# A hybrid decoder layer on eight cores: the tail keys' values as strips of raw weights, the own tile last, two projections in column halves, and one projection moved ahead of the last keys

## The chip, the cores and the metric

The kernel runs as one program on the 8 NeuronCores of one Trainium2 chip, without communication between the cores. Its time is the device time of the slowest core in microseconds. Cores 0 to 3 form one die, 4 to 7 the other. An execution has a span (first to last instruction of a core) and a little around it.

## The reference, cut to what matters

The layer has 16 meta tokens ahead of 512 tokens, T = 528 positions, and a model width of 1024. All data is float32.

```python
hn = rms_norm(h_res, norm_mix_gain)
q, k, v = part(0), part(1), part(2)          # hn @ w_in, 16 heads of 64
fg = part(3) + b_forget                      # forget gate, one column a head
glu_in = part(4) + b_glu                     # 2048 columns
gate_attn, gate_conv = sigmoid(part(5)), sigmoid(part(6))
a = forgetting_attention(q, k, v, fg) @ w_attn_out
u = glu_in[..., :D_CONV] * sigmoid(glu_in[..., D_CONV:])
c = causal_depthwise_conv(u, conv_dw_w, conv_dw_b)      # 31 taps
c = silu(layer_norm(c, gain, bias)) @ w_conv_out + b_conv_out
h_res = h_res + (gate_attn * a + gate_conv * c) @ w_out
hn = rms_norm(h_res, norm_mlp_gain)
h_res = h_res + square(relu(hn @ w_mlp_up)) @ w_mlp_down
y = rms_norm(h_res, final_norm_gain)[:, N_META:]
```

Attention is causal softmax over `q.k / 8` plus a difference of the forget gates' running log sums.

## The kernel before, in words

**Tiling.** Each core owns 64 tokens and computes everything for them. For those it needs queries, gates, GLU inputs (with a halo of 30 earlier tokens) and the MLP. Keys, values and the forget gate are needed for all 528 positions, and every core computes them all. The positions come as four tiles of 128 rows, `x_rows`, and a tail of 16 (528 = 4 x 128 + 16). The tail's rows stand behind the halo and the own tokens in one more tile, `xo` (the own tile, `OWN_TILE`, 110 rows).

**Two kinds of matmul.** What serves the own 64 tokens alone runs as plain fp32 (`native_unit`, line 1003; `glu_step`, line 1025): the 64 tokens are stationary, a weight chunk of 512 columns moves, two chunks side by side in two halves of the array's columns; a matmul of this kind leaves two records in the trace. The halo's part of `glu_step` (line 1039) uses four strips of 32 rows instead. Values and keys (`value_tile`, `keys`) run in the faster fp32r form, in three passes of a high and a low part: ScalarE copies a raw weight piece to its high part (`hi_until`, line 509), VectorE subtracts it to get the low part (`lo_until`, line 709), in the memory of the raw piece. The activations `hn_hi` and `hn_lo` are split the same way (`high_x`, `low_x`). The tail's rows have a stationary tile of their own, `hn_tail`, with high and low part side by side in 48 columns. So `value_tile` for tile 4 takes two passes, four matmuls a piece, and ScalarE and VectorE add both parts at the end (`keep_values`).

**Weights.** All weights are cut into 144 pieces of 512 KB, numbered in the order of `PIECE_AT` (lines 81 to 124): values' pieces 0 and 1, eight of Q, values' piece 2 (number 10), 16 of GLU, values' piece 3 (number 27), keys 0 to 4, gates GA and GC, the second half of the values, convolution output CO, keys 5 to 7, attention output AO, mixing output WO, and the MLP. SP issues their loads strictly in that order (`load`, line 411). There are 28 slots, and others are added as rooms come free (`MORE_SLOTS`, line 160): ten after `keys(7)`. A load waits until the count `piece_used` has passed the slot's former piece.

**Order of work.** Each engine's program is written out by hand; nothing is planned or scheduled by a tool. TensorE's (from line 1133): transposes of the five tiles (`turn_x`) mixed with the first value tiles; Q; GLU; the forget gate; then heads in pairs 0 to 3: keys, scores, transposed probabilities (`turn_probs`), sums (`attend`); GA, GC and the second half of the values; matmuls for mean and variance of the convolution's layer norm (lines 1189, 1192); CO; the heads 4 to 7 with pieces of CO and AO between them; AO, WO and the MLP. GpSimd multiplies the convolution's taps in 32 steps (line 478) and VectorE adds each (`add_taps`, line 765) between its steps for the heads. `keep_out` (line 760) copies a pair's sums from bank 7 to `att` and counts `att_s`.

**Around the mixing.** After AO, ScalarE copies its rows in two halves (line 675), TensorE turns them (line 1222), VectorE gates and adds them (lines 898, 901), then comes WO, whose rows VectorE adds to the residual in two halves (line 908), TensorE turns them (line 1230), and VectorE scales them for the MLP (line 911).

## Time and profile before

| | us |
|---|---|
| median of 3 runs | 298.21 |
| the three runs | 289.79, 298.21, 298.46 |
| the profiled execution | 289.73 |
| its span, slowest core (3) | 287.7 |
| spans of the eight cores | 282.7 to 287.7 |
| TensorE busy, core 3 | 266.1 (93%) |
| VectorE, ScalarE, GpSimd busy | 103.8, 76.3, 59.4 |
| DMA | 79.40 MB, mean 276 GB/s |

The page and the answers of the trace give times from the start of the span. PE is TensorE, DVE VectorE, ACT ScalarE, POOL GpSimd, SP the engine that issues the weight loads; a q behind a name is that engine's sequencer. L420 is line 420 of the kernel. A row of the order of time holds the start, the duration, engine, line, operation, what it writes and reads, and in brackets how long the engine stood idle before it and what ended that. PEclk is the granted TensorE clock as a share of 2.4 GHz.

### The profile page before, as it was taken

How to read it: one execution, taken by the hardware profiler on the slowest of the kernel's cores; microseconds unless marked ns; L12 is line 12 of the kernel's file. 1: busy time of each engine (PE TensorE's matmuls, PEld its weight loads, DVE VectorE, ACT ScalarE, POOL GpSimd, SP SyncE). 2: the span in 40 equal slices, each digit the busy share in tenths (PEclk: the TensorE clock that was granted, in tenths of full speed). 3: DMA queues.
4: the chain of work that ended last, by engine and by line, in shares of the span. 5: the costliest groups of instructions: out<-in, count | busy, mean ns of one | idle time of the engine just before them, and what ended most of it. 6: DMA issues, size and time to landing. Idle time of an engine off the chain costs nothing.

```text
span 287.7 us, 3847 instructions; the slowest of 8 cores (282.7 to 287.7 us)
## 1 busy us (share of the span) xinstructions
PE 266.1 (93%) x1570; PEld 160.7 (56%) x1570; DVE 103.8 (36%) x157; ACT 76.3 (27%) x121; POOL 59.4 (21%) x58
## 2 busy tenths in 40 slices
PE   5679999999999999999999999999799999999771
PEld 1668555225898999743777579975333333333220
DVE  0793100011869799866546403222411001000001
ACT  2782101013543543241055303223000011000202
POOL 2002000000474797999300000000000000000000
PEclk9979999999999999999999999999999999999997
DMA  6999999999999982279995588229999999999951
GB/s 166 306 340 329 327 350 316 321 341 325 340 336 344 305 299 77 75 237 310 346 330 165 187 257 287 75 86 261 325 341 342 350 342 298 314 353 332 346 219 36
DMA packets 22383, 79.40 MB, mean 276 GB/s; under 512 B 2542, under 2 KB 2926, under 8 KB 22367
## 3 DMA queue, kind: packets, MB, share of 16 engines
q1 hardware_dynamic: 22203, 78.90, 83.7%
q8 instruction: 12, 0.20, 0.3%
q10 hardware_dynamic: 164, 0.27, 0.3%
q14 instruction: 4, 0.03, 0.1%
HBM read 78.90 MB, written 0.26 MB: 275 GB/s over the span
## 4 chain that ended last, share of the span: by engine, by line
PE 84%; DMA 10%; DVE 2%; ACT 1%; issue 1%; SPq 1%; DVEq 0%
PE ps L1020 30%; PE ps L992 19%; PE ps L1087 17%; DMA raw_hi<-weights 6%; PE ps L1034 5%; DMA raw<-weights 3%; PE ps L1039 3%; PE ps L1105 2%; PE ps L1129 2%; PE ps L1120 2%; PE ps L971 1%; PE ps L1062 1%; PE ps L959 1%; PE ps L1102 1%; PE ps L1050 1%
## 5 line engine op out<-in xcount | busy, mean ns | idle before, releaser
L478 POOL TENSOR_TENSOR early<-u,prm 128x496 f32<-128x496 f32 x24 | 39.0, 1652 | 47.0 <-DVE u L813 37.6
L714 DVE TENSOR_TENSOR w_lo<-raw,w_hi 128x1024 fp32r<-128x1024 f32 x16 | 23.1, 1446 | 36.1 <-ACT w_hi L516 36.1
L1020 PE MATMUL ps<-raw,cv 128*64 128x512 f32 x128 | 32.0, 594 | 0.3 <-DVE cv L911 0.3
L992 PE MATMUL ps<-w_hi,hn_hi 128*128 128x512 f32 x64 | 26.5, 415 | 1.9 <-DVE hn_lo L730 1.9
L1087 PE MATMUL ps<-hn_hi,w_hi 128*128 128x264 f32 x128 | 26.9, 291 | 0.7 <-ACT k_sb L568 0.7
L1087 PE MATMUL ps<-hn_hi,w_lo 128*128 128x264 f32 x128 | 26.1, 285 | 0.0
L1087 PE MATMUL ps<-hn_lo,w_hi 128*128 128x264 f32 x128 | 26.0, 285 | 0.0
L992 PE MATMUL ps<-w_hi,hn_lo 128*128 128x512 f32 x64 | 25.6, 400 | 0.0
L992 PE MATMUL ps<-w_lo,hn_hi 128*128 128x512 f32 x64 | 25.5, 398 | 0.0
L516 ACT ACTIVATE w_hi<-raw 128x1024 fp32r<-128x1024 f32 x16 | 16.8, 1050 | 25.9 <-DMA raw<-weights 16.6
L1020 PE MATMUL ps<-raw,xs 128*64 128x512 f32 x96 | 21.6, 595 | 0.0
L918 DVE TENSOR_TENSOR f_own<-relu 128x512 f32<-128x512 f32 x4 | 2.8, 692 | 51.6 <-ACT relu L688 51.6
L1087 PEld LDWEIGHTS ps<-hn_hi,w_hi 128*128 128x128 f32 x128 | 20.0, 188 | 2.1 <-ACT k_sb L568 0.9
L1020 PEld LDWEIGHTS ps<-raw,cv 128*64 128x64 f32 x128 | 10.4, 137 | 17.2 <-issue 17.2
L1087 PEld LDWEIGHTS ps<-hn_hi,w_lo 128*128 128x128 f32 x128 | 19.8, 189 | 0.0
L1087 PEld LDWEIGHTS ps<-hn_lo,w_hi 128*128 128x128 f32 x128 | 19.8, 188 | 0.0
L770 DVE TENSOR_REDUCE cv<-early 128x16 f32<-128x496 f32 x24 | 15.7, 663 | 7.1 <-POOL early L478 6.9
L501 POOL TENSOR_TENSOR early<-h_rows,early 128x248 f32<-128x248 f32 x1 | 0.7, 712 | 84.8 <-DVE h_rows L928 84.8
L992 PEld LDWEIGHTS ps<-w_hi,hn_hi 128*128 128x128 f32 x64 | 12.2, 190 | 6.9 <-issue 3.7
L1020 PE MATMUL ps<-raw,early 128*64 128x512 f32 x60 | 14.5, 597 | 0.9 <-DVE early L901 0.9
L1020 PE MATMUL ps<-raw_extra,f_own 128*64 128x512 f32 x48 | 11.3, 601 | 3.6 <-DMA raw_extra<-weights 2.0
L1034 PE MATMUL ps<-raw,xs 128*64 128x512 f32 x64 | 14.6, 598 | 0.0
(179 smaller groups left out, 354.0 us busy)
## 6 DMA issues: line engine op xcount, KB each, us to landing
raw<-weights SPq DMA_DIRECT2D x118, 512.0 KB, 18.1
raw_extra<-weights SPq DMA_DIRECT2D x16, 512.0 KB, 16.9
x_rows<-x_all SPq DMA_DIRECT2D x4, 512.0 KB, 9.0
raw_hi<-weights SPq DMA_DIRECT2D x4, 512.0 KB, 17.5
raw_conv<-weights SPq DMA_DIRECT2D x2, 512.0 KB, 13.1
raw_own<-weights SPq DMA_DIRECT2D x2, 512.0 KB, 12.5
raw_q<-weights SPq DMA_DIRECT2D x1, 512.0 KB, 19.1
raw_pt<-weights SPq DMA_DIRECT2D x1, 512.0 KB, 18.5
```

Of the source, the lines that this page charges most:

```text
L478: nc.gpsimd.tensor_tensor(products[PRODUCT_AT[i]], windows, taps, ALU.mult).then_inc(conv_mult, 1)
L516: A(hi_of(s), raw_of(s), ACT.Copy).then_inc(split_hi, 1)
L714: V.tensor_tensor(lo_of(s), raw_of(s), hi_of(s).bitcast(F32), ALU.subtract).then_inc(split_lo, 1)
L770: V.tensor_reduce(cv[:, m, part_ * CONV_TOKENS:(part_ + 1) * CONV_TOKENS], products[PRODUCT_AT[i]], AX_X, ALU.add).then_inc(conv_sum, 1)
L992: last = mm(out_, a, b, start=k == 0 and j == 0, stop=k == KT - 1 and j == len(passes) - 1)
L1020: last = mm(ps[f * OWN:(f + 1) * OWN, bank, :], st[:, k, :], raw_of(s)[:, kk * CHUNK:(kk + 1) * CHUNK], start=start and n == 0 and kk == 0 ...
L1034: mm(ps[f * OWN:(f + 1) * OWN, BANK["gates" if c >= 2 else "values"], :], xs[:, k, HALO:], raw_of(s)[:, cols], start=k == 0, stop=k == KT - 1)
L1039: last = mm(ps[c * HALO_ROWS:(c + 1) * HALO_ROWS, HALO_BANK, :], xs[:, k, 0:HALO_ROWS], raw_of(s)[:, cols], start=k == 0, stop=k == KT - 1)
L1087: last = mm(k_ps[:, half], w, a[:, k, half], start=k == 0 and j == 0, stop=k == KT - 1 and j == 2)
L1105: last = mm(s_ps[:, half], q_sb[:, p, :], k_sb[:, p % K_BUFS, half], start=False, stop=True)
L1120: last = nc.tensor.transpose(turned_p[:, cols], probs[:, cols], ident[:, :])
L1129: last = mm(o_ps[h * HD:(h + 1) * HD, :], vals[:, t, cols], pt[:, t, h * OWN:(h + 1) * OWN], start=t == 0, stop=t == NKT - 1)
```

## The change

**Tail values.** `hn_tail` and its passes are gone. The own tile's copy `xs` is 16 columns wider and holds the tail tokens in fp32; `value_tail` multiplies them with the raw weights, 256 columns in each of four 32-row strips (two halves of k, two halves of the columns). The two parts in k are added in `keep_values`, by halves. Since the low part overwrites the raw piece, `lo_until` waits for `tail_done` first; for the first two pieces the low part has a room of its own (`lo_first`).

**Order of the tiles.** `X_ORDER` puts the own tile last: its load, norm, transposes and splits come after the four key tiles, and value piece 0 is loaded behind the first key tile.

**Halves.** AO and WO run through `halves_unit`: 256 columns a matmul, two banks, and in the last step the first half of the columns is finished first (`ao_half`, `wo_half`), so that the copy or addition of it can begin.

**CO.** All four steps of CO come ahead of `keys(5)`, its last two pieces ahead of the keys' in the order of loads, and ScalarE copies its rows at head 5 instead of 7.

**Bank of GC.** GC goes to bank 7 (before 6, now the tail's), with a wait for `att_s` 4 ahead of it.

```diff
@@ order of pieces, banks
-V_LAST = ((2, 3, 0, 1, 4), (0, 1, 2, 3, 4))
+V_LAST = ((2, 3, 0, 1), (0, 1, 2, 3))
+X_ORDER = (1, 2, 3, 4, OWN_TILE)
-_add_unit(CO, 0, 3)
+_add_unit(CO)
 for _p in range(5, PAIRS):
     _add(("k", _p), [0])
-_add_unit(CO, 3)
-BANK = {Q: 7, "gates": 1, "values": 0, GA: 0, GC: 6, CO: 0, AO: 2}
+BANK = {Q: 7, "gates": 1, "values": 0, GA: 0, GC: 7, CO: 0}
+AO_BANKS, WO_BANKS = (2, 3), (4, 7)
+        def tail_sum(kk, h):
+            row = 32 * (2 * kk + h)
+            return ps[row:row + TAIL, V_BANK + NKT - 1, 0:CHUNK // 2]
@@ SP
-            sp.dma_start(xo, x_own).then_inc(x_in[OWN_TILE], 16)
             for i in range(1, X_TILES):
                 sp.dma_start(x_tile(i), x_all[(i - 1) * P:i * P, :]).then_inc(x_in[i], 16)
-                if i == 2:
+                if i == 1:
                     load(0)
-            for s in range(1, 6):
+            load(1)
+            sp.dma_start(xo, x_own).then_inc(x_in[OWN_TILE], 16)
+            for s in range(2, 6):
                 load(s)
@@ ScalarE
             root(0)
+            hi_until(1)
             root(1)
+            high_x(0)
             root(2)
-            high_x(0)
-            hi_until(1)
             high_x(1)
+            hi_until(2)
             root(3)
             high_x(2)
-            hi_until(2)
...
-                if p == 7:
+                keep_probs(p)
+                if p == 5:
                     copy_rows(CO, last_of(CO), 0.5)
-                keep_probs(p)
...
-            act.wait_ge(piece_used, last_of(AO) + 1)
+            act.wait_ge(ao_half, 1)
             for j in range(2):
+                if j:
+                    act.wait_ge(piece_used, last_of(AO) + 1)
+                A(y_rows[:, 0, j * CHUNK // 2:(j + 1) * CHUNK // 2], ps[:, AO_BANKS[j], 0:CHUNK // 2], ACT.Copy, scale=0.5
+                  ).then_inc(a_copied, 1)
@@ VectorE
+                    if s in TAIL_FIRST:
+                        dve.wait_ge(tail_done, TAIL_FIRST.index(s) + 1)
                     V.tensor_tensor(lo_of(s), raw_of(s), hi_of(s).bitcast(F32), ALU.subtract).then_inc(split_lo, 1)
...
                 if p < 2:
                     lo_until(splits_to("k", p + 3))
-                if p == 2:
-                    lo_until(splits_to("v", 1, 0))
                 add_taps(4)
...
-            dve.wait_ge(piece_used, last_of(WO) + 1)
+            dve.wait_ge(wo_half, 1)
             for j in range(2):
+                if j:
+                    dve.wait_ge(piece_used, last_of(WO) + 1)
+                V.tensor_tensor(h_rows[:, cols], ps[:, WO_BANKS[j], 0:CHUNK // 2], x_late[:, cols], ALU.add).then_inc(h_ready, 1)
@@ TensorE
+            def value_tail(v, i):
+                s = PIECE_AT[("v", v), i]
+                wait_landed(pe, s)
+                for kk in range(2):
+                    for h in range(2):
+                        row = 32 * (2 * kk + h)
+                        first = kk * CHUNK + h * CHUNK // 2
+                        last = mm(tail_sum(kk, h), xs[:, 2 * i + kk, XO:], raw_of(s)[:, first:first + CHUNK // 2],
+                                  start=i == 0, stop=i == PER_CHUNK - 1)
+                last.then_inc(tail_done if s in TAIL_FIRST else piece_used, 1)
...
+            def halves_unit(unit, st, banks, first=0, end=PER_CHUNK, half_done=None):
...
+                    final = n == PER_CHUNK - 1
+                    for a, b_ in itertools.product(range(2), range(2)):
+                        j, kk = (a, b_) if final else (b_, a)
+                        k, cols = 2 * i + kk, slice(kk * CHUNK + j * CHUNK // 2, kk * CHUNK + (j + 1) * CHUNK // 2)
                         for f, s in enumerate(pieces):
+                            last = mm(ps[f * OWN:(f + 1) * OWN, banks[j], 0:CHUNK // 2], st[:, k, :], raw_of(s)[:, cols],
+                                      start=n == 0 and kk == 0, stop=final and kk == 1)
+                            if j == 1 and kk == 1:
                                 last.then_inc(piece_used, 1)
+                        if final and j == 0 and kk == 1:
+                            last.then_inc(half_done, 1)
...
-            for i in range(3):
-                turn_x(i)
+            turn_x(0)
+            turn_x(1)
             pe.wait_ge(gain_copied, 1)
             value_tile(0, 0, 0)
-            turn_x(3)
+            turn_x(2)
             value_tile(0, 0, 1)
             value_tile(0, 1, 0)
+            value_tile(0, 1, 1)
+            turn_x(3)
+            value_tile(0, 0, 2)
+            value_tile(0, 1, 2)
             turn_x(4)
-            value_tile(0, 1, 1)
+            value_tile(0, 0, 3)
+            value_tile(0, 1, 3)
             pe.wait_ge(own_kept, 1)
-            for t in range(2, NKT):
-                for i in range(2):
-                    value_tile(0, i, t)
+            pe.wait_ge(x_lo, X_TILES)
+            for i in range(3):
+                value_tail(0, i)
             native_unit(Q, ...)
...
             for i in range(PER_CHUNK):
+                if i == 3:
+                    value_tail(0, 3)
                 glu_step(i)
...
             attend(3)
+            value_tail(1, 0)
+            value_tail(1, 1)
+            pe.wait_ge(att_s, 4)
             native_unit(GC, xs[:, :, HALO:XO], BANK[GC], 0, 2)
             turn_rows(GA)
+            value_tail(1, 2)
+            value_tail(1, 3)
             native_unit(GC, xs[:, :, HALO:XO], BANK[GC], 2)
...
-            native_unit(CO, cv, BANK[CO], 0, 3)
+            native_unit(CO, cv, BANK[CO])
             keys(5)
...
             attend(5)
-            native_unit(CO, cv, BANK[CO], 3)
+            halves_unit(AO, att, AO_BANKS, 0, 1)
             turn_probs(6)
             scores(7)
             attend(6)
-            native_unit(AO, att, BANK[AO], 0, 2)
+            halves_unit(AO, att, AO_BANKS, 1, 2)
             turn_probs(7)
-            native_unit(AO, att, BANK[AO], 2, 3)
+            halves_unit(AO, att, AO_BANKS, 2, 3)
             attend(7)
             turn_rows(CO)
-            native_unit(AO, att, BANK[AO], 3)
+            halves_unit(AO, att, AO_BANKS, 3, half_done=ao_half)
...
-            native_unit(WO, mix, WO_BANK)
+            halves_unit(WO, mix, WO_BANKS, half_done=wo_half)
```

## Rows read from the trace of the kernel before

**Rows 1.** The page, section 4: shares of the chain by engine.
```profile
PE 84%; DMA 10%; DVE 2%; ACT 1%; issue 1%; SPq 1%; DVEq 0%
```

**Rows 2.** The chain in order of time, core 3: start, duration, what.
```profile
183.78 6.05 PE ps L1087 x48
...
216.45 13.95 PE ps L1020 x64
...
230.40 0.60 PE ps L1050 x4
...
261.39 17.66 DMA raw_hi<-weights
...
279.18 1.96 PE ps L1020 x8
```

**Rows 3.** Windows of core 3: busy time of each engine, PEclk, DMA share, GB/s.
```profile
185.00:190.00 5.00, 5.00 (x43) 5.00 (x42) 0.40 (x1) 0.12 (x1) 0.00 (x0) 1.00 0.00 0
```

**Rows 4.** SP's own queue in order of time, core 3: start, duration, issue.
```profile
190.24 5.64 SPq L420 DMA_DIRECT2D raw_extra<-weights  x8
```

**Rows 5.** TensorE in order of time, core 3: the tail tiles ahead of Q.
```profile
31.08 0.39 PE L992 MATMUL ps<-w_hi,hn_tail 128*48 128x512 f32 x1
...
32.70 0.39 PE L992 MATMUL ps<-w_lo,hn_tail 128*48 128x512 f32 x1
```

**Rows 6.** The chain again: the halo's strips, and one `attend`.
```profile
50.84 1.85 PE ps L1039 x16
...
191.52 0.73 PE ps L1129 x20
```

**Rows 7.** TensorE in order of time, core 3: first value matmul.
```profile
16.54 0.47 PE L992 MATMUL ps<-w_hi,hn_hi 128*128 128x512 f32 x1 [1.85 <-DVE hn_lo L730]
```

**Rows 8.** Loads issued around 14 us, core 3: durations, starts, landing.
```profile
L420 SPq DMA_DIRECT2D raw<-weights x2: 1052/1052/1052, 13.4 to 14.5; - x2
...
DMA to landing us min/median/max: 17.0/17.1/17.2
```

**Rows 9.** The chain again: GC, variance, head 7, stops at the mixing.
```profile
128.36 3.44 PE ps L1020 x16
...
149.80 0.17 PE ps L1192 x2
...
192.25 1.72 PE ps L1020 x8
...
194.93 0.89 PE ps L1105 x4
...
205.66 0.39 ACT y_rows L675
...
214.86 0.44 DVE h_rows L908
```

**Rows 10.** VectorE in order of time, core 3: scalings, splits, a copy.
```profile
104.60 4.31 DVE L758 TENSOR_SCALAR probs<-probs,small 128x528 f32<-128x528 f32 x1
...
115.79 2.62 DVE L714 TENSOR_TENSOR w_lo<-raw,w_hi 128x1024 fp32r<-128x1024 f32 x1
...
133.71 0.22 DVE L763 COPY early<-ps 128x64 f32<-128x64 f32 x1
...
154.68 1.22 DVE L714 TENSOR_TENSOR w_lo<-raw,w_hi 128x1024 fp32r<-128x1024 f32 x1
...
197.67 0.50 DVE L758 TENSOR_SCALAR probs<-probs,small 128x528 f32<-128x528 f32 x1
```

**Rows 11.** GpSimd in order of time, core 3: products of taps.
```profile
115.53 4.24 POOL L478 TENSOR_TENSOR early<-u,prm 128x496 f32<-128x496 f32 x2
...
121.20 2.96 POOL L478 TENSOR_TENSOR early<-u,prm 128x496 f32<-128x496 f32 x2
```

**Rows 12.** Windows of core 3: columns as in group 3.
```profile
17.40:20.80 3.40, 3.40 (x14) 2.96 (x13) 3.36 (x5) 2.54 (x5) 0.00 (x0) 0.52 0.98 349
```

**Rows 13.** TensorE in order of time, core 7: first value matmul.
```profile
15.44 0.47 PE L992 MATMUL ps<-w_hi,hn_hi 128*128 128x512 f32 x1 [1.51 <-DVE hn_lo L730]
```

More of the change, by code:

```diff
@@ L143, in splits_to @@
     return SPLITS.index(PIECE_AT[(what, c), i]) + 1
+V_PIECES = [PIECE_AT[("v", v), i] for v in range(2) for i in range(PER_CHUNK)]
+TAIL_FIRST = V_PIECES[2:]
 RAW = 28
@@ L253, in build @@
         pt = sb("pt", [P, NKT, P])
+        with same_room() as first:
+            lo_first = [first("lo_first0", [P, PIECE], F32R)]
         y_rows = sb("y_rows", [P, 2, CHUNK])
@@ L265, in build @@
             gain_row, ones_row = first("gain_row", [1, D]), first("ones_row", [1, P])
+        with same_room() as first:
+            lo_first.append(first("lo_first1", [P, PIECE], F32R))
         u = sb("u", [P, KT, XO])
         ug = sb("ug", [P, KT, XO])
-        xs = sb("xs", [P, KT, XO])
-        hn_tail = sb("hn_tail", [P, KT, F_LO + TAIL], F32R)
+        xs = sb("xs", [P, KT, XO + TAIL])
         with same_room() as first:
@@ L555, in keep_values @@
                     t = V_LAST[v][order]
[L556 removed]
+                    act.wait_ge(v_done, (NKT - 2) * v + order + 1)
                     if v:
@@ L736, in keep_values @@
                     t = V_LAST[v][order]
-                    dve.wait_ge(v_done, (NKT - 1) * v + order + 1)
+                    if order == 1:
+                        dve.wait_ge(v_done, (NKT - 2) * v + order + 1)
+                    else:
+                        dve.wait_ge(piece_used, PIECE_AT[("v", v), PER_CHUNK - 1] + 1)
                     if v:
@@ L980, in value_tile @@
                 if v == 0 and i == 0:
-                    pe.wait_ge(x_lo, X_TILES if n == TAIL else t + 2)
+                    pe.wait_ge(x_lo, t + 1)
                 for kk in range(2):
@@ L985, in value_tile @@
                     rows = slice(t * P, t * P + n)
-                    if n == TAIL:
-                        passes = ((hn_tail[:, k, :], whi), (hn_tail[:, k, :], wlo))
-                    else:
-                        passes = ((hn_hi[:, k, rows], whi), (hn_lo[:, k, rows], whi), (hn_hi[:, k, rows], wlo))
-                    for j, (a, b) in enumerate(passes):
-                        out_ = ps[0:F_LO + TAIL if n == TAIL else n, V_BANK + t, :]
-                        last = mm(out_, a, b, start=k == 0 and j == 0, stop=k == KT - 1 and j == len(passes) - 1)
@@ L993, in value_tile @@
-                if t == NKT - 1:
-                    last.then_inc(piece_used, 1)
-                elif i == PER_CHUNK - 1:
-                    last.then_inc(v_done, 1)
-            def values(v, i, tiles=range(NKT)):
-                for t in tiles:
-                    value_tile(v, i, t)
-            def native_unit(unit, st, bank, first=0, end=PER_CHUNK, start=True, stop=True):
+                    for j, (a, b) in enumerate(((hn_hi, whi), (hn_lo, whi), (hn_hi, wlo))):
+                        last = mm(ps[:, V_BANK + t, :], a[:, k, rows], b, start=k == 0 and j == 0, stop=k == KT - 1 and j == 2)
@@ new lines, in value_tile, with values @@
+                return last
+            def values(v, i, tiles=range(NKT - 1)):
+                for t in tiles:
+                    last = value_tile(v, i, t)
+                    if t == (V_LAST[v][-1] if i == PER_CHUNK - 1 else NKT - 2):
+                        last.then_inc(piece_used, 1)
+                    elif i == PER_CHUNK - 1:
+                        last.then_inc(v_done, 1)
+            def value_tail(v, i):
+                s = PIECE_AT[("v", v), i]
+                wait_landed(pe, s)
+                for kk in range(2):
+                    for h in range(2):
+                        row = 32 * (2 * kk + h)
[3 more added lines that the diff above has]
+                last.then_inc(tail_done if s in TAIL_FIRST else piece_used, 1)
@@ new lines, in native_unit @@
+            def native_unit(unit, st, bank, first=0, end=PER_CHUNK, start=True, stop=True):
+                what, b = unit
+                for n in range(first, end):
+                    i = ROW_ORDER[what][n]
+                    pieces = [PIECE_AT[(what, 2 * b + f), i] for f in range(2)]
+                    for s in pieces:
+                        wait_landed(pe, s)
+                    if unit == ("up", 0):
+                        pe.wait_ge(h_scaled, n // 2 + 1)
+                    for kk in range(2):
+                        k = 2 * i + kk
+                        for f, s in enumerate(pieces):
+                            last = mm(ps[f * OWN:(f + 1) * OWN, bank, :], st[:, k, :], raw_of(s)[:, kk * CHUNK:(kk + 1) * CHUNK],
+                                      start=start and n == 0 and kk == 0, stop=stop and n == PER_CHUNK - 1 and kk == 1)
+                            if kk == 1:
+                                last.then_inc(piece_used, 1)
@@ L1033, in glu_step @@
                         f = c % 2
-                        mm(ps[f * OWN:(f + 1) * OWN, BANK["gates" if c >= 2 else "values"], :], xs[:, k, HALO:], raw_of(s)[:, cols],
+                        mm(ps[f * OWN:(f + 1) * OWN, BANK["gates" if c >= 2 else "values"], :], xs[:, k, HALO:XO], raw_of(s)[:, cols],
                            start=k == 0, stop=k == KT - 1)
@@ L1074, in keys @@
                 if p in (0, 5):
-                    both = 3 + 1 if p else 2
+                    both = 4 + 1 if p else 2
                     pe.wait_ge(v_by_act, both)
@@ L1184, in _ @@
             turn_rows(GC)
-            values(1, 0, range(2, NKT))
+            values(1, 0, range(2, NKT - 1))
             pe.wait_ge(summed, 1)
```

109 lines of the change are left out of this document (52 added, 57 removed).

## The prediction, made before the changed kernel had run

> **What bounds the kernel now.** I read the page's chain first. TensorE holds 84% of it and DMA 10% [rows 1], so the question is where DMA takes over. The chain in order of time, on core 3, the slowest, answers it: late in the MLP one transfer of weights, issued at 261.39 us and landing 17.66 later, sets the start of the last eight matmul records [rows 2]. The windows show a queue that moves 0 GB/s from 185 to 190 us [rows 3], and SP's rows where the gap ends: the burst of `raw_extra` loads is issued at 190.24 us [rows 4], just after `keys(7)` ends at 183.78 + 6.05 = 189.83 us [rows 2]. By the order of pieces in the code, piece 91 is the first that waits for those keys, so 53 of the 144 pieces are issued behind them, the last landing at 279.05 us. That is 89.2 us for 53 pieces, 1.68 each. The end is therefore the time at which `keys(7)` ends plus the pieces still to come times 1.68 us. TensorE alone would be earlier: from 216.45 us eight MLP units (two take 13.95) cost 56 us, four turns 2.4 and one stop for relu and square 1.4, which is 276.2, against 279.18 + 1.96 = 281.14 seen [rows 2]. It waits about 4.9 us for weights in that stretch.
>
> So each step has two prices: what it moves the end of `keys(7)` by, and what lies behind that and is hidden by those 4.9 us.
>
> **The tail's matmuls.** A tail tile is four 512-column matmuls in a rhythm of 0.23 us (eight from 31.08 to 32.70 [rows 5]), 0.93 us; there are eight such tiles, 7.4 us. In their place stand eight times four fp32 matmuls of 256 columns in four 32-row strips. The nearest row is the halo's strips: 16 records (8 matmuls) of 512 columns in 1.85 us; four of half the width scale to 0.46. The lower end is `attend`, 20 records of 64 columns in 0.73, so 0.29 for eight [rows 6]. I take 0.5 us; ends 0.3 and 0.93 (no gain).
>
> **The start.** The first value tile waited 1.85 us for a tile's low part [rows 7], which now comes ahead of the own tile's work. But `value_tail(0, 2)` stands ahead of Q and needs piece 10, wanted only at 40 us before. By count it is the second of two loads issued from 13.4 to 14.5 us and landing 17.0 to 17.2 later [rows 8]: 31.6 us. With 0.5 for the strips Q starts at 32.1; before, it followed the last tail matmul at 32.70 [rows 5] by 0.3, at 33.0. That is -0.9, whatever else the reordered start gains; ends 0 and -1.5. It includes two tail tiles and three strips. Behind Q the tail tiles of pieces 2 and 3 go (-1.9) and one block of strips comes (+0.5): -1.4. Its piece 27 lies 17 pieces behind piece 10, at 1.68 us each about 60.2 us; TensorE asks for it 1 to 2 us later, an estimate, no wait.
>
> **The new wait.** The gate unit GC moves from bank 6 to bank 7, where `attend(3)` has its sums, so TensorE now waits for VectorE's copy of them (`att_s` 4). VectorE copies behind 29 tap sums that follow GpSimd's products: `attend(3)` ended at 128.36 [rows 9], the copy at 133.71 + 0.22 = 133.93 us [rows 10], 5.57 later, and nobody on TensorE waited. Queued behind the new wait are GC, the turns, the second half's values and so everything up to `keys(7)`. What shortens it: two blocks of strips go first (1.0), and VectorE's split of piece (v1, 0) leaves the loop over heads. It took 2.62 us at 115.79 [rows 10], and GpSimd needed 4.24 us for two products instead of 2.96 [rows 11], so the copy comes 1.28 earlier. Wait: 5.57 - 1.0 - 1.28 = 3.3 us. Ends: 1.9, if all 2.62 of the split comes back, and 4.6, if nothing does.
>
> While TensorE stands still its clock may fall. On core 3 it was granted 0.52 from 17.4 to 20.8 us, the lower level of 1.2 GHz [rows 12], after the stretch of 1.85 us of idle time [rows 7]: 1.7 us lost. Core 7 idled 1.51 us there and went on at the quick rhythm, 0.47 for its first matmul [rows 13]. I take half, 0.9 us; ends 0 and 1.7. The Trainium skill ("TensorE: Matmul & The Clock Gate", section "HAM oscillation — how this bites in real kernels") says that waits between bursts of matmuls put the array back to half rate, so that the next burst starts cold. By it the term would be 1.7 us and the sum 0.8 higher.
>
> **The second half of the values.** Four tail tiles go (-3.7), strips ahead of the wait (+1.0) and behind it (+1.0) come. But cover goes too: `values(1, 2)` shrinks from 28 matmuls to 24, 5.6 us. From the variance matmul at 149.80 [rows 9] the chain through silu to the low part of (v1, 3) ends at 154.68 + 1.22 = 155.90 [rows 10], 5.9 after the matmul's end less its own 0.17; TensorE would be there after 5.7. A new wait of 0.2 us.
>
> **Convolution output.** Its last step (1.72 us [rows 9]) comes ahead of `keys(5)` and so of `keys(7)`: +1.75 with its entry. Its two pieces move ahead in the queue as well, and by the slot order 51 instead of 53 pieces wait behind `keys(7)`. The queue is empty there [rows 3], so the two land in its gap: -3.4 us. Ends: 0 and -3.4; the 0 would need the gap to close, so I take -3.4. ScalarE's copy of the rows moves from head 7 to head 5, behind probabilities already turned; nobody waits.
>
> With one step less between `attend(6)` and `turn_probs(7)`, TensorE arrives 0.73 + 1.72 = 2.45 us after the scores. These end at 194.93 + 0.89 = 195.82 [rows 9], and probabilities were ready at 197.67 + 0.50 = 198.17 [rows 10], 2.35 later. No wait, by 0.1.
>
> **Halves.** With two banks ScalarE copies the first half of AO, and VectorE adds the first half of WO, while TensorE does the second. That takes a copy of 0.39 us and an addition of 0.44 with their starts off the chain [rows 9], about 1.1 us. The units pay with twice the matmuls of half the width: 32 records take 7.0 us [rows 2], 64 at the strips' 0.116 each [rows 6] take 7.4, 0.4 more per unit. The net 0.3 us lies behind `keys(7)`, inside the 4.9 us of waiting for weights: I cost it at nothing. Without that cover it is -0.3 (ends -1.1 and +0.8).
>
> **Sum.** End of `keys(7)`: -0.9 - 1.4 + 1.0 + 3.3 + 0.9 - 3.7 + 1.0 + 0.2 + 1.75 = +2.2. Fewer pieces: -3.4. Together -1.2 us on the profiled execution's 289.7 (span 287.7 and 2.0 around it): 288.5 us. The runs shown have a median of 298.21, 1.029 times that execution; for such a median the forecast is 288.5 x 1.029 = 297.0 us, which I give. Its own range is 285.5 to 291.5 by the profile, from the ends above taken together, or 294 to 300 by the median.
>
> **The rivals.**
> *The wait is not there.* If VectorE's copy comes by the time the strips are done, 3.3 and 0.9 go: 284.3 us (292.6 by the median). For it: a core's chains of GpSimd and TensorE both move with the start. Against: VectorE's order is unchanged and GpSimd's rhythm too [rows 10, 11].
>
> *The copy comes later still (slower than before).* VectorE and GpSimd collided once: a scaling that takes 0.50 us late in the kernel took 4.31 at 104.60 [rows 10]. Heads shifted against the products could put another such stop in front of the copy: 3.8 us on TensorE's path, 292.3 (300.9). It makes the kernel slower than before from where the copy comes 1.2 us later than forecast. For it: the row. Against: one such stop in the four heads.
>
> *The two pieces come no earlier.* If the gap before `keys(7)` closes, the 3.4 are lost: 291.9 (300.4). The 0 GB/s speaks against it.
>
> **Chances.** Forecast 0.57, no wait 0.16, later copy 0.15, no earlier pieces 0.12. A difference of 2% is about what a measurement of this kernel can tell from no change: under 283.9 or over 295.5 by the profile. The forecast gives 0.04 to the faster side, the no-wait case two thirds of its own (0.11) where strips and start go well too; of the two slower cases a third (0.09) lies beyond, where they meet with the full clock loss. Faster 0.15, within 2% 0.76, slower 0.09. The range has to hold the profiled execution's level and the median's: 285.0 to 300.5.
>
> **What would show it.** Right: a TensorE wait of about 3 us behind `attend(3)`, released by VectorE's copy into `att`; a wait for piece 10 ahead of Q; `keys(7)` ending near 192 us and the last weights landing 86 us later; AO's and WO's copies beside TensorE, with the wait for weights at the end unchanged. Wrong: no wait at GC, strips far from 0.5 us a block, or TensorE busy to the end of the MLP, in which case the halves count after all.

## The result, and the profile after

The changed kernel took 295.0 us, the median of four runs (294.03 to 296.15). Four runs of the kernel before on the same chip gave 289.79, 289.99, 298.21 and 298.46. Some executions of any version, the two at 298 among them, are longer because two or more cores are granted a lower TensorE clock over much of their time; everything below compares executions, and cores, where that is not so. That makes the change 1.8% slower: the ratio is 1.0178, with an interval of 1.0112 to 1.0243, clear of no change but not of the 2% that the prediction called its measure. The forecast was 288.5 us at this level, 1.2 us faster, and the number given for it, 297.0, scaled that to the median of the runs shown. Both the sign and the size at this level were wrong. The stated range, 285.0 to 300.5, holds 295.0 only because it also had to hold the median's level; the range by the profile, 285.5 to 291.5, does not hold the profiled 294.68.

The profiled execution has a span of 292.7 us where the one before had 287.7. The spans and mean clocks of its cores:

```profile
core 0: 286.9 us, clock 0.990
core 1: 290.3 us, clock 0.992
core 2: 285.5 us, clock 0.996
core 3: 289.0 us, clock 0.992
core 4: 285.2 us, clock 0.997
core 5: 291.9 us, clock 0.983
core 6: 289.7 us, clock 0.985
core 7: 292.7 us, clock 0.976
```

The slowest core is now core 7, not core 3, and the longer spans go with the lower clocks: 285.2 us at 0.997, 292.7 us at 0.976. The chain of the whole kernel, here that of core 7, has moved in part from TensorE to its neighbours ([rows 1], of core 3, gave TensorE 84%, VectorE 2% and GpSimd nothing):

```profile
PE 61%; DMA 12%; POOL 8%; DVE 8%; SPq 4%; ACT 2%; issue 2%; DVEq 0%; ACTq 0%
```

The chain of waits of core 7 in order of time (start, duration, what) shows where:

```profile
13.62 18.19 DMA raw<-weights
32.48 8.71 PE ps L1053 x32
...
125.09 7.29 POOL early L496 x5
...
133.26 6.33 PE ps L1053 x16
...
191.22 6.05 PE ps L1144 x48
...
220.93 13.95 PE ps L1053 x64
...
265.62 18.18 DMA raw_extra<-weights
283.94 1.96 PE ps L1053 x8
```

Two new waits stand in it. Q starts behind the landing of piece 10, and GC behind GpSimd's last products of taps, through VectorE's sums and its copy. Everything from `keys(7)` on, which ends at 191.22 + 6.05 = 197.27 us, has the old form [rows 2]: TensorE through the MLP, then one transfer of weights, then the last eight records. On TensorE itself, in order of time (idle time and its releaser in brackets), core 7 shows

```profile
28.98 1.06 PE L1036 MATMUL ps<-raw,xs 128*16 128x256 f32 x16
31.85 0.62 PE L1036 MATMUL ps<-raw,xs 128*16 128x256 f32 x8 [1.82 <-DMA raw<-weights]
32.41 8.78 PE L1053 MATMUL ps<-raw,xs 128*64 128x512 f32 x32
...
128.36 1.06 PE L1036 MATMUL ps<-raw,xs 128*16 128x256 f32 x16
133.26 6.33 PE L1053 MATMUL ps<-raw,xs 128*64 128x512 f32 x16 [3.84 <-DVE early L791]
```

and core 4 of the same execution shows

```profile
127.26 1.06 PE L1036 MATMUL ps<-raw,xs 128*16 128x256 f32 x16
131.28 3.65 PE L1053 MATMUL ps<-raw,xs 128*64 128x512 f32 x16 [2.96 <-DVE early L791]
```

The two blocks of strips take 1.06 us together, as forecast. Then TensorE stands still, 3.84 us on the one core and 2.96 on the other, for VectorE's copy. And then the same 16 records take 6.33 us on core 7 and 3.65 us on core 4. Q, 32 records, took 8.78 us on core 7 behind its wait of 1.82 and 7.09 on all other cores. The windows of both cores (busy time and count of TensorE, weight load, VectorE, ScalarE and GpSimd; granted clock; DMA share; GB/s) say why:

```profile
core 4: us, PE busy (x) PEld busy (x) DVE busy (x) ACT busy (x) POOL busy (x), PEclk, DMA share, GB/s
...
131.00:134.00 3.00, 2.72 (x14) 1.01 (x16) 3.00 (x4) 0.00 (x0) 3.00 (x2) 1.00 0.90 292
134.00:138.00 4.00, 4.00 (x34) 1.47 (x32) 2.96 (x4) 0.60 (x1) 1.78 (x2) 1.00 1.04 293
...
core 7: us, PE busy (x) PEld busy (x) DVE busy (x) ACT busy (x) POOL busy (x), PEclk, DMA share, GB/s
...
131.00:134.00 3.00, 0.74 (x2) 0.30 (x4) 2.23 (x4) 0.00 (x0) 3.00 (x3) 0.64 0.97 315
134.00:138.00 4.00, 4.00 (x12) 1.16 (x10) 4.00 (x4) 0.00 (x0) 2.26 (x2) 0.50 0.75 283
```

After the wait core 7 was granted 0.50, the level of 1.2 GHz, over at least four microseconds; core 4 kept 1.00. All eight cores side by side, in us, with `keys(7)` and the end of the last matmuls against the same core before:

| core | wait at GC | 16 records of GC | end of keys(7) | against before | end of the last matmuls | against before |
|---|---|---|---|---|---|---|
| 0 | 2.96 | 5.33 | 193.81 | +5.0 | 280.13 | +0.3 |
| 1 | 3.03 | 5.24 | 194.96 | +7.5 | 283.47 | +7.3 |
| 2 | 2.99 | 3.65 | 192.26 | +3.0 | 278.66 | -0.1 |
| 3 | 3.01 | 3.65 | 193.14 | +3.3 | 282.25 | +1.1 |
| 4 | 2.96 | 3.65 | 192.61 | +3.3 | 278.39 | -2.4 |
| 5 | 3.67 | 6.37 | 197.36 | +9.8 | 285.12 | +7.4 |
| 6 | 3.67 | 6.52 | 196.08 | +8.3 | 282.90 | +5.1 |
| 7 | 3.84 | 6.33 | 197.27 | +9.5 | 285.88 | +6.1 |

The stretch from `keys(7)` to the end shrank from 90.5 us (mean of eight cores) to 87.4, by 3.1. So two quantities describe the change: the end of `keys(7)` came 3.0 to 9.8 us later, and 3.1 us came back behind it.

Three details complete the reading. SP's queue and the window beside it show that the empty queue before `keys(7)` is still there, and that the transfers of weights set off again when its keys are done, as in [rows 3, 4]:

```profile
181.83 15.79 SPq L438 DMA_DIRECT2D raw<-weights  x3
197.67 3.63 SPq L438 DMA_DIRECT2D raw_extra<-weights  x5
...
192.00:197.00 5.00, 5.00 (x44) 5.00 (x43) 0.66 (x2) 0.10 (x2) 0.00 (x0) 1.00 0.00 0
```

And VectorE on core 7 shows what the copy stood behind, sums that themselves wait 0.77 us each for a product of GpSimd's:

```profile
132.41 0.67 DVE L798 TENSOR_REDUCE cv<-early 128x16 f32<-128x496 f32 x1 [0.77 <-POOL early L496]
132.99 0.21 DVE L791 COPY early<-ps 128x64 f32<-128x64 f32 x1
```

### The profile page after: what moved, and what is told of

Same layout as the page of the kernel before. It is cut to its first block, busy times and chain, and to the rows that moved or that the text cites. A ratio compares the mean times of both kernels' runs of the same rounds, so it can differ in the third digit from the quotient of the medians.

```text
span 292.7 us, 4045 instructions; the slowest of 8 cores (285.2 to 292.7 us)
## 1 busy us (share of the span) xinstructions
PE 266.3 (91%) x1666; PEld 162.8 (56%) x1666; DVE 103.3 (35%) x158; ACT 76.9 (26%) x122; POOL 58.6 (20%) x57
## 4 chain that ended last, share of the span: by engine, by line
PE 61%; DMA 12%; POOL 8%; DVE 8%; SPq 4%; ACT 2%; issue 2%; DVEq 0%; ACTq 0%
PE ps L1053 24%; PE ps L1144 10%; PE ps L1016 8%; DMA raw<-weights 6%; DMA raw_extra<-weights 6%; POOL early L496 6%; PE ps L1075 5%; PE ps L1091 5%; DVE w_lo L737 3%; SPq L438 3%; PE ps L1096 3%; POOL y_rows L496 2%; PE ps L1000 1%; PE ps L1162 1%; PE ps L1186 1%
## 5 line engine op out<-in xcount | busy, mean ns | idle before, releaser
L1053 PE MATMUL ps<-raw,cv 128*64 128x512 f32 x136 | 33.5, 594 | 0.0
L1053 PE MATMUL ps<-raw,xs 128*64 128x512 f32 x96 | 26.0, 696 | 3.8 <-DVE early L791 3.8
L1053 PEld LDWEIGHTS ps<-raw,cv 128*64 128x64 f32 x136 | 11.2, 137 | 18.4 <-issue 18.4
L1016 PE MATMUL ps<-w_lo,hn_hi 128*128 128x512 f32 x48 | 18.9, 395 | 0.0
L1053 PEld LDWEIGHTS ps<-raw,xs 128*64 128x64 f32 x96 | 7.5, 159 | 19.5 <-issue 15.2
L1053 PE MATMUL ps<-raw_extra,f_own 128*64 128x512 f32 x56 | 13.1, 600 | 3.7 <-DMA raw_extra<-weights 2.1
L1075 PE MATMUL ps<-raw,early 128*64 128x256 f32 x120 | 14.8, 381 | 0.6 <-DVE early L927 0.6
```

What stands on the lines that cost most here:

```text
L1016: last = mm(ps[:, V_BANK + t, :], a[:, k, rows], b, start=k == 0 and j == 0, stop=k == KT - 1 and j == 2)
L1053: last = mm(ps[f * OWN:(f + 1) * OWN, bank, :], st[:, k, :], raw_of(s)[:, kk * CHUNK:(kk + 1) * CHUNK], start=start and n == 0 and kk == 0 ...
L1075: last = mm(ps[f * OWN:(f + 1) * OWN, banks[j], 0:CHUNK // 2], st[:, k, :], raw_of(s)[:, cols], start=n == 0 and kk == 0, stop=final and k ...
```

## The experiments

Two theories stood after the result. **Idle and clock**: the loss is GC's wait for the bank that `attend(3)` used, plus the clock that falls during such a stop, on some cores and not on others; the slowest core is one of those. **Other work**: the strips, the earlier convolution step or the halves cost more than forecast, or the fallen clock only happens to coincide with the wait. Experiments 1 to 4 ran on one chip, 5 to 8 on a second, 9 to 11 on a third, each with its own runs of the kernel before. Those on the second chip (296.94 to 298.97 us) do not compare, so experiments 5 to 8 are read by their traces and against each other; a time there set beside one of another chip is good to about 2 us only, since the same kernel took 287.04 us in experiment 4 and 289.36 in experiment 9.

**1. The changed kernel once more.** No edit.

> The changed kernel unaltered, as the measure for the others on this chip. Both theories expect its 294 to 296 us again, 1 to 2% above the kernel before, with the wait of 3.0 to 3.8 us ahead of GC on every core, and GC's first 16 records at 5.3 to 6.4 us on some cores and 3.6 on others.

Measured: 293.85, 294.13 and 294.77 us, against 289.69 and 289.88 of the kernel before on this chip. The waits at GC are 2.89 to 3.82 us on all cores; the 16 records take 3.65 us on cores 4 and 6 and 5.04 to 6.64 on the other six. Cores 0, 2 and 6 also had Q at the lower clock, 8.65 to 8.78 us. So the waits are fixed, and which cores lose clock behind them is not: in the first profile cores 2, 3 and 4 kept it.

**2. GC in bank 5, so that nobody waits for the copy.**

```diff
-BANK = {Q: 7, "gates": 1, "values": 0, GA: 0, GC: 7, CO: 0}
+BANK = {Q: 7, "gates": 1, "values": 0, GA: 0, GC: 5, CO: 0}
...
             value_tail(1, 1)
-            pe.wait_ge(att_s, 4)
             native_unit(GC, xs[:, :, HALO:XO], BANK[GC], 0, 2)
```

> The changed kernel with GC's sums in bank 5, which nobody uses at that time, and so without the wait for the copy of head pair 3's sums. Theory (the wait at GC and the lowered clock behind it are the loss): GC starts 3 to 3.8 us earlier on every core and runs at 3.6 us for 16 records; keys(7) ends 4 us earlier on cores whose clock held and 6 to 7 earlier on the others; the time is 288 to 290.5 us, at or below the kernel before. Rival 1 (the copy is waited for anyway, at the mean's matmul): the wait only moves, 293 us or more. Rival 2 (the start is the loss: piece 10 and a low clock in Q): 294 to 295 us, and keys(7) moves by less than 1 us.

Measured: 287.71 to 289.01 us in four runs, median 288.85. TensorE on core 0:

```profile
128.46 1.06 PE L1036 MATMUL ps<-raw,xs 128*16 128x256 f32 x16
129.44 3.65 PE L1053 MATMUL ps<-raw,xs 128*64 128x512 f32 x16
```

The 16 records take 3.65 us on every core, and `keys(7)` ends at 188.8 to 191.5 us. One bank number takes back 5 us of time, with all other parts of the change still in, and brings the median 0.9 us below the two runs of the kernel before. The theory of the strips, the step or the halves falls as the cause of the loss. The start's wait is still there on six cores, with its price on this one:

```profile
31.95 0.62 PE L1036 MATMUL ps<-raw,xs 128*16 128x256 f32 x8 [2.24 <-DMA raw<-weights]
32.51 8.78 PE L1053 MATMUL ps<-raw,xs 128*64 128x512 f32 x32
```

**3. The wait stays, but TensorE is kept busy in it.** Fourteen matmuls into bank 5, whose result nobody reads, stand ahead of the wait.

```diff
             value_tail(1, 1)
+            for _ in range(14):
+                mm(ps[:, 5, :], hn_hi[:, 0, 0:P], hn_hi[:, 1, 0:CHUNK], start=True, stop=True)
             pe.wait_ge(att_s, 4)
```

> The changed kernel with 14 further matmuls of 512 columns (a product that nobody reads, into bank 5) ahead of the wait at GC, 3.0 us of work inside a wait of 3.0 to 3.8. Theory (TensorE's standing still lowers its clock): GC starts when it did, the 16 records take 3.6 us on every core instead of up to 6.4, and the time is 2 to 3 us below that of the changed kernel, 292 to 293. Rival (the clock falls for a reason outside the core's own idleness): the 16 records stay at 5 to 6.4 us on some cores and the time stays within 0.5 us of the changed kernel's.

Measured: 291.37, 293.6 and 294.11 us. TensorE on core 6:

```profile
128.32 3.49 PE L1245 MATMUL ps<-hn_hi 128*128 128x512 f32 x14
132.32 3.65 PE L1053 MATMUL ps<-raw,xs 128*64 128x512 f32 x16 [0.51 <-DVE early L791]
```

On all eight cores the 16 records take 3.65 us, none the 5.04 to 6.64 of six cores in experiment 1; at most 0.64 us of the wait is left idle. GC starts no earlier than in the changed kernel (131.1 to 133.3 us against 130.8 to 133.3), so what is gone is the clock's price alone. So it is TensorE's standing still, and not the time of the wait or what other engines do in it, that lowers the clock. The gain in time is 0 to 3 us in these three runs; the traces separate it more clearly than the times, since `keys(7)` ends at 192.4 to 194.7 us where experiment 1 had 194.1 to 196.8.

**4. Bank 5, and piece 10's strips moved into Q.** Piece 10 is then asked for behind three quarters of Q.

```diff
-            for i in range(3):
+            for i in range(2):
                 value_tail(0, i)
-            native_unit(Q, xs[:, :, HALO:XO], BANK[Q])
+            native_unit(Q, xs[:, :, HALO:XO], BANK[Q], 0, 3)
+            value_tail(0, 2)
+            native_unit(Q, xs[:, :, HALO:XO], BANK[Q], 3)
```

> GC's sums in bank 5 without the wait, and the strips of piece (v0, 2) after three of Q's four steps instead of ahead of Q. Theory: on top of what bank 5 alone gives, Q starts at 30 to 31 us on every core instead of 31.7 to 34.1, with no wait for piece 10, so keys(7) ends another 1.5 to 3 us earlier and the time is 286 to 288.5 us. Rival (what is gained ahead of the heads is waited for again at the next landed piece or at a split): the time is that of bank 5 alone within 0.5 us.

Measured: 286.33 to 287.63 us in four runs, median 287.04, 1.8 below experiment 2 and 2.7 below the kernel before. Q starts at 30.4 to 31.6 us instead of 32.2 to 34.2, and it takes 7.80 us on all cores, 7.09 plus the strips: no core loses clock there. `keys(7)` ends at 188.6 to 190.3, by the means of eight cores 0.9 us earlier than in experiment 2, where 1.5 to 3 was expected. Of the 1.8 us by which Q starts earlier, 0.7 are strips that now run inside it. And the rival was right in part: the strips of the next piece, number 27, now wait for it on five cores, 0.34 to 1.50 us, which no core did before or in experiment 2. Core 4:

```profile
62.26 0.62 PE L1036 MATMUL ps<-raw,xs 128*16 128x256 f32 x8 [1.50 <-DMA raw<-weights]
```

**5. Experiment 4, with AO and WO in whole rows again.** One bank each, copied and added after the last matmul, as before.

```diff
-            halves_unit(AO, att, AO_BANKS, 3, half_done=ao_half)
+            native_unit(AO, att, BANK[AO], 3)
...
-            halves_unit(WO, mix, WO_BANKS, half_done=wo_half)
+            native_unit(WO, mix, 3)
```

> The version with both repairs (GC in bank 5, strips of piece 10 within Q), but AO and WO in whole 512-column matmuls with one bank each, as in the kernel before. Theory (the end is set by the last weights, 86 to 88 us after keys(7), so what happens between the two is hidden): the MLP starts 0.3 to 1.3 us later after keys(7), TensorE waits that much less for weights, and the time is that of the repaired version within 0.5 us (287.0). Rival (TensorE's path sets the end on some cores): 0.5 to 1.3 us slower, 287.6 to 288.4.

Measured: 287.65 us in the one run to compare. It lies between the two theories and comes from another chip than the 287.04, so the traces have to decide. The chain of core 0 from the mixing projection on:

```profile
205.31 7.11 PE ps L1053 x32
214.03 13.95 PE ps L1053 x64
...
256.71 17.84 DMA raw_extra<-weights
```

and the same core with halves (experiment 9, whose `keys(7)` ends at 189.31 us where this one's ends at 189.12):

```profile
204.89 7.15 PE ps L1075 x64
212.99 13.95 PE ps L1053 x64
...
255.12 18.80 DMA raw_extra<-weights
```

From the end of `keys(7)` the MLP starts 24.91 us later in whole rows and 23.68 later in halves: the halves save 1.2 us there. Then the chain turns to the last transfer. From the end of `keys(7)` to that of the last matmuls it is 87.5 us without halves on core 0 and 86.7 with them. By the means of eight cores it is 87.46 without, and 87.45 (experiment 4) and 88.41 (experiment 9) with them, so no saving shows, within the 1 us by which two profiles of one kernel differ. TensorE's rows say where it went: its stops for weights behind 225 us add up to 1.0 us a core without halves and 2.0 with them (experiment 4). On cores 1, 2 and 6 TensorE has no such stop without halves; there the halves could count, but these are not the slowest cores.

**6. The convolution output's last step and its two pieces behind `keys(7)` again**, on top of experiment 4; the ring's order and ScalarE's copy go with it.

```diff
-_add_unit(CO)
+_add_unit(CO, 0, 3)
 for _p in range(5, PAIRS):
     _add(("k", _p), [0])
+_add_unit(CO, 3)
...
-            native_unit(CO, cv, BANK[CO])
+            native_unit(CO, cv, BANK[CO], 0, 3)
...
             attend(5)
-            halves_unit(AO, att, AO_BANKS, 0, 1)
+            native_unit(CO, cv, BANK[CO], 3)
...
             attend(6)
-            halves_unit(AO, att, AO_BANKS, 1, 2)
+            halves_unit(AO, att, AO_BANKS, 0, 2)
```

> The version with both repairs, but CO's last step and its two pieces behind keys(7) again, as in the kernel before. Theory (53 instead of 51 pieces wait behind keys(7), 1.68 us each): keys(7) ends 1.7 us earlier, the last eight matmuls stand 3.4 us further behind it (90 to 91 us instead of 86.5 to 88.5), and the time is 1.7 us longer than the repaired version's, near 288.7. Rival (the pieces' place in the queue does nothing, only TensorE's order counts): keys(7) ends 1.7 us earlier and so does everything, 285.5.

Measured: 288.46 to 290.71 us, median 289.59; experiment 5, on the same chip, had 287.65. `keys(7)` ends 2.1 us earlier than in experiment 4 by the means of eight cores (186.4 to 187.5), 0.4 of which was there at the end of `attend(3)`, and the stretch behind it lasts 90.99 us, 3.5 more than the 87.45 of experiment 4. Experiment 5, with the step and the pieces in front, gives the same differences on this chip, 2.1 and 3.5. Against experiment 9's 88.41 the second would be 2.6. Both terms of the forecast are borne out in size, the pieces' within that 1 us: a step costs 1.7 us ahead of `keys(7)`, and its two pieces give about 3.5 back behind it. The rule for the end holds for an edit of either sign.

**7. VectorE copies `attend(3)` ahead of the last tap sums**, in the changed kernel with its bank 7 and its wait.

```diff
-            add_taps(3)
             keep_out(3)
+            add_taps(3)
             lo_until(splits_to("v", 1, 1))
```

> The changed kernel with GC still in bank 7 and its wait, but VectorE copies head pair 3's sums ahead of its last three tap sums instead of behind them. Theory (the wait is VectorE's order: three sums at GpSimd's 1.46 us are 4.4 us, more than the 2.9 to 3.8 of the wait): no wait or under 0.3 us, no lowered clock in GC, time as with bank 5 alone, 287.7 to 289.5. Rival (VectorE is behind as a whole, so the copy stays late): a wait of 2 us or more stays and the time is above 291.

Measured: 288.78 and 289.47 us. In the profiled execution cores 2 to 5 can be read; on core 3, VectorE and then TensorE:

```profile
130.82 0.22 DVE L791 COPY early<-ps 128x64 f32<-128x64 f32 x1 [0.66 <-PE ps L1186]
130.97 0.67 DVE L798 TENSOR_REDUCE cv<-early 128x16 f32<-128x496 f32 x1
...
130.70 1.06 PE L1036 MATMUL ps<-raw,xs 128*16 128x256 f32 x16
131.69 3.65 PE L1053 MATMUL ps<-raw,xs 128*64 128x512 f32 x16
```

The copy now waits for TensorE, not the other way round, GC follows the strips at once, and the records take 3.65 us on these four cores. The wait was VectorE's order of work, and changing that order is worth about as much as changing the bank, 5 us by times of different chips.

**8. One step of AO and its two pieces ahead of `keys(5)` too**, on top of experiment 4, with AO in whole rows.

```diff
 _add_unit(CO)
+_add_unit(AO, 0, 1)
...
             native_unit(CO, cv, BANK[CO])
+            native_unit(AO, att, BANK[AO], 0, 1)
```

> The version with both repairs, and AO's first step with its two pieces ahead of keys(5) as well (AO in whole matmuls in bank 1, the CO rows turned into bank 0 while the last probabilities are copied). Theory (each two pieces used ahead of keys(7) take 3.4 us off what comes behind it and cost 1.7 us of TensorE ahead of it, as long as the queue stands empty there): keys(7) ends 1.7 us later, the last matmuls follow it 83 to 85 us later, and the time is 1 to 1.7 us below the repaired version, 285.4 to 286. Rival (the gap is used up by CO's two pieces, or TensorE becomes the bound at the end): 0.5 us better at most, or worse by up to 1.7.

Measured: 297.2 to 298.2 us in five runs, none of which compares. In the profile cores 0 to 5 can be read: `keys(7)` ends 1.7 us later than in experiment 4, the stretch behind it lasts 84.4 to 85.3 us, 2.8 less than in experiment 4, and their last matmuls end at 274.1 to 277.4 us. Cores 6 and 7, with a clock of 0.94, end at 288. Two more pieces ahead of `keys(7)` gave 2.8 us, where 1.68 each would be 3.4, for a step of 1.7. On four of the six cores TensorE no longer stops for weights at the end, so the rule for the end reaches its limit here, where TensorE's own work sets the time. A time for this version is missing.

**9. Experiment 4 again, in five rounds.** No edit against it.

> The version with both repairs again, beside the next two on one chip. All theories expect 286 to 288 us, 0.5 to 1.3% below the kernel before.

Measured: 288.41 to 289.97 us against 290.93 to 292.92 of the kernel before on this chip: a ratio of 0.9921 (0.9891 to 0.9952). The ratio is in the expected band; the time is not, since the kernel before is slower on this chip too. With the two waits taken out, the change is 0.8% faster than the kernel before. The wait for piece 27 is there again, 0.20 to 2.38 us on six cores. Q on core 5, with the strips of piece 10 as the row of eight:

```profile
33.11 5.37 PE L1053 MATMUL ps<-raw,xs 128*64 128x512 f32 x24
38.41 0.63 PE L1036 MATMUL ps<-raw,xs 128*16 128x256 f32 x8
38.96 1.94 PE L1053 MATMUL ps<-raw,xs 128*64 128x512 f32 x8
```

**10. Experiment 8 again.**

> AO's first step and its two pieces ahead of keys(5) on top of both repairs, again. The cores that ran undisturbed had their last matmuls 84.4 to 85.3 us behind keys(7) instead of 86.5 to 88.5, with keys(7) 1.7 us later. Theory (TensorE's price of 1.7 is paid back with 2 to 3 us of the queue): 0.5 to 1.2 us below the version with both repairs. Rival (the slowest core is bound by TensorE after keys(7), so nothing comes back): equal or up to 1 us slower.

Measured: 287.42 us in one run, 1.0 to 2.6 below experiment 9, and about 298 to 299, once 327, in the others. The profiled execution has cores 0, 1, 4 and 5 at a mean clock of 0.94. Windows of core 0, then of core 2 (columns as above):

```profile
205.00:285.00 80.00, 77.53 (x334) 29.17 (x334) 6.30 (x14) 7.36 (x13) 0.00 (x0) 0.83 0.85 282
...
205.00:285.00 80.00, 69.51 (x354) 27.53 (x350) 7.65 (x17) 9.51 (x19) 0.71 (x1) 0.99 0.88 293
```

Core 0 is granted 0.83 through the MLP, core 2 0.99. Whether this version meets that more often than the others, because its TensorE waits less for weights, or whether these eleven executions fell so by chance, stays open. That it is faster at the full clock rests on one run.

**11. The changed kernel, wait at GC included, with piece 10's strips in Q.** The edit is that of experiment 4 without the bank.

> The changed kernel with its wait at GC, but with the strips of piece (v0, 2) after three of Q's four steps. Theory (the wait for piece 10 and the low clock that can follow it in Q are a loss of their own, 1 to 3 us a core, and independent of the wait at GC): Q starts at 30 to 32 us with no low clock in it, the wait at GC stays at 3 to 3.8 us with up to 6.4 us for 16 records behind it, and the time is 1.5 to 2.5 us below the changed kernel's, 292 to 293. Rival (VectorE's copy does not move with TensorE, so the wait at GC grows by what the start gains): 294 to 295.

Measured: 294.02 to 296.07 us, the time of the rival, a ratio of 1.0106 (1.0062 to 1.0151) on a chip where the kernel before has 290.93 to 292.92; the changed kernel itself was not run there. Q starts at 30.2 to 32.2 us and no core runs it at the lower clock, but `attend(3)` ends no earlier than in the changed kernel (127.9 against 127.7, means of eight cores). The waits at GC did not grow, as the rival had it; they are 2.84 to 3.86 us, and the records behind them take 5.26 to 6.65 us on five cores. What was gained at the start went before GC: all eight cores now wait for piece 27, 0.52 to 2.16 us. On core 5, the slowest, whose `keys(7)` ends at 199.5, the clock falls behind that wait as well, and 16 records take 5.35 us instead of 3.65:

```profile
64.57 0.62 PE L1036 MATMUL ps<-raw,xs 128*16 128x256 f32 x8 [2.11 <-DMA raw<-weights]
65.13 5.35 PE L1091 MATMUL ps<-raw,xs 128*64 128x512 f32 x16
```

Piece 27 is there only at 61.8 to 64.6 us, so the earlier start of Q has for the most part moved the wait from piece 10 to piece 27.

## Why the prediction was wrong, step by step

**What held.** The bound: the time is the end of `keys(7)` plus the pieces behind it. The strips: 0.43 to 0.62 us a block, 0.5 taken. The new wait: 2.96 to 3.84 us, 3.3 taken; the copy came 3.95 us after the end of `attend(3)` on core 3 instead of the 5.57 of [rows 9, 10]. The two pieces: 3.1 us by the means of eight cores, 3.5 in experiment 6, 3.4 taken. The convolution step: +1.7. The halves at nothing: borne out by experiment 5 within 1 us, though for another split than the one given. The units pay 0.04 us for their doubled matmuls (7.15 against 7.11), not 0.4, so the saving is 1.2 us and not 0.3; the wait for weights takes it up on the cores that wait. That cover was counted too large, at 4.9 us: in the kernel before TensorE's stops for weights behind 225 us add up to 2.8 us on core 3 and 0.7 to 3.4 on the eight cores.

**The step that failed: the clock behind the wait.** The sum took 0.9 us, half of what core 3 had lost at the start [rows 12], with ends of 0 and 1.7, because core 7 had idled 1.51 us without a loss [rows 13]. The wait is twice as long, and it cost 0 on three cores, 1.6 to 1.7 on two and 2.7 to 2.9 on three (the excess over 3.65 us). The upper end was too low, and a mean of the two ends was the wrong kind of number: a price that each core pays or does not pay enters the time as the slowest of eight, so it had to go in at its upper end. That alone would not have saved the forecast: with 1.7 the sum gives 289.3 us, still the wrong sign. It missed a price of up to 2.9 in GC and the whole of the next step. The prediction cited the Trainium skill ("TensorE: Matmul & The Clock Gate", section "HAM oscillation — how this bites in real kernels"), by which waits between bursts leave the next burst cold. The trace agrees on the five cores with more than 5 us for the 16 records, and experiment 3 agrees on all eight, but three cores stood still for 2.96 to 3.01 us and stayed at 1.00.

**The same fault at the start.** The new wait for piece 10 is there on all eight cores, 0.22 to 1.82 us, as forecast. Its end came from one core and from a count of loads. On core 3 the load was issued at 14.76 us and landed 18.11 later, at 32.87 and not at 31.6, so that Q started at 33.47, +0.5 and not -0.9; on core 5 it started at 34.12, 3.3 later than before. And where the clock fell behind this wait, on core 7, Q took 8.78 us instead of 7.09. The prediction gave the start's wait no clock price at all, though the row it used for GC's [rows 7, 12] was a stop of that very length. Nor did the reordered start gain anything ahead of it: TensorE now waits 0.82 to 2.49 us for the second tile's norm, from the start of the first value matmul to that of the sixth it takes 2.3 us on seven cores (1.2 to 1.4 on six cores before), and the last value matmul starts at 29.9 us instead of 29.6, means of eight cores.

**The sum over one core.** It was made on core 3, the slowest before. For cores 3 and 7, each against itself:

| step, us | forecast | core 3 | core 7 |
|---|---|---|---|
| start of Q | -0.9 | +0.5 | +1.3 |
| Q to the end of `attend(3)` | -1.4 | -1.0 | +0.9, of it 1.7 clock in Q |
| to the start of GC (strips and wait) | +4.3 | +4.0 | +4.8 |
| clock in GC | +0.9 | 0 | +2.7 |
| GC to the end of `keys(7)` | -0.75 | -0.2 | -0.2 |
| end of `keys(7)` | +2.2 | +3.3 | +9.5 |
| from there to the end | -3.4 | -2.2 | -3.4 |

On core 3 the start is most of the miss, and the two stretches without a large new wait brought 1.0 us less than forecast. The trace has small waits in them: 0.44 us ahead of the forget gate, for VectorE's copy of the first half's last value tile (no core had it before; behind the last values there is now one tile's less work to cover it, and the prediction did not list it), and 0.37 for the low part of (v1, 3), where 0.2 was forecast. On core 7 the clock is 4.4 of the 9.5 us. Core 3 at +1.1 would have been no change that can be measured; the result is core 7's.

**The rivals.** The case without a wait fell. So did the later copy: it came 3.9 to 4.8 us after the end of `attend(3)` on all cores, where the forecast had 4.3 and the rival 8.1. The pieces did come earlier. The slower case that came true was not among them. It should have been: "the clock falls at both waits, and the slowest core has both", whose price could be read from [rows 7, 12] as 1.7 us at each. It would have given 291.0 us; the rest, up to the profiled 294.68, is for the most part Q's later start on core 7 (+1.3 against -0.9) and GC's 2.7 against 1.7.

**What stays open.** Which cores lose the clock is not explained. Cores 0 and 4 stood still equally long, 2.96 us, and one fell and the other didn't; the waits of 3.67 to 3.84 us fell on all three cores of the first profile, but in experiment 1 core 4 waited 3.72 and kept its clock. Why the price of a fall in GC is 1.4 us on one core and 3.0 on another is open too. And the wait for piece 27 was not repaired in any version with both repairs.

## What to carry to other kernels

Price a new wait of TensorE as its length plus what the lower clock costs behind it, and take that second part at its upper end when the time is the slowest of eight cores. Before a tile is given a bank that another engine still has to empty, look where that engine's copy stands in its own order: here one bank number, or one line moved on VectorE, was worth 5 us. And a strip of work that needs a late transfer belongs inside a unit whose weights are there, not ahead of it; then look at the next transfer in the queue, for here the earlier start was in part waited for again at piece 27.

## What the runs showed of the hardware

- Behind a stop of TensorE of 2.8 to 3.9 us, 5, 6 and 5 of 8 cores in three profiles with the wait at GC took 5.0 to 6.7 us for 16 records that take 3.65 at full clock. Ahead of Q, behind stops of 1.82 to 2.62 us, 32 records took 8.58 to 8.79 us instead of 7.09 on nine cores of five profiles (the changed kernel, experiments 1, 2, 3 and 7); core 1 of experiment 1 stood still for 2.12 us and took 7.09. At piece 27 core 5 of experiment 11 fell behind 2.11 us, and core 1 of experiment 9 kept its clock behind 2.38. With 14 matmuls of 512 columns in the gap, which left at most 0.64 us of it, no core fell.
- The fall is not fixed to a core, nor to the length of the stop within these ranges. Where it comes it costs 1.4 to 3.0 us.
- A unit of 64 matmuls of 256 columns took 7.15 us where 32 of 512 took 7.11: in two column groups, halving the width costs 0.04 us a unit.
- A load of 512 KB issued early in the kernel landed 18.1 us later on cores 3 and 7 of the changed kernel, where the count had been made with 17.2, and the first moment of Q differed by up to 2.4 us between cores.
